# A three-pass split matrix feed-forward: TensorE's eleven column pairs written out, and four buffers for the split down weights

**Profile.** The page is one execution under the profiler, slowest core; times in us unless marked ns, Lnnn a source line. Parts: engine busy times, 40 slices in busy tenths (PEclk is TensorE's granted clock), DMA queues, the critical chain, the costliest instruction groups (busy, mean ns, idle before and its releaser), DMA issues.

```text
span 2881.0 us, 40660 instructions
## 1 busy us (share of the span) xinstructions
PE 2540.8 (88%) x16047; PEld 2390.4 (83%) x16047; DVE 1222.1 (42%) x2814; ACT 621.4 (22%) x1097; POOL 901.7 (31%) x557
## 2 busy tenths in 40 slices
PE   5999999999976889999797439788799999999996
PEld 3999999999975689999554326788699999999995
DVE  1322222222233889999754652343512322222224
ACT  4211111111013432322454204100411111111113
POOL 1623222222214113988000520422542222222220
PEclk6999999999987999999997657899899999999998
DMA  3111111111021124543241110610121111111101
GB/s 103 59 45 45 58 44 44 45 45 45 16 96 41 52 74 132 184 159 110 104 156 53 30 16 3 227 52 15 52 67 44 45 45 45 45 45 45 45 16 59
DMA packets 183645, 187.44 MB, mean 65 GB/s; under 512 B 18612, under 2 KB 164264, under 8 KB 180888
## 3 DMA queue, kind: packets, MB, share of 16 engines
q1 hardware_dynamic: 163432, 131.06, 15.3%
q0 software_dynamic: 2944, 35.65, 3.4%
q10 hardware_dynamic: 17120, 18.52, 1.9%
HBM read 157.99 MB, written 25.78 MB: 64 GB/s over the span
## 4 chain that ended last, share of the span: by engine, by line
PE 43%; DVE 11%; issue 8%; POOL 4%; ACT 3%; DMA 0%; SPq 0%; DVEq 0%; ACTq 0%; POOLq 0%
PE ps L232 17%; PE ps L248 9%; PE ps L1896 3%; PE ps L1882 3%; PE ps L606 3%; DVE x_T L788 3%; PE ps L897 1%; PE ps L1631 1%; PE ps L885 1%; DVE selection_moves L776 1%; POOL normed_split L110 1%; DVE x_T L1648 1%; PE ps L84 1%; ACT probs L975 1%; PE ps L910 1%
## 5 line engine op out<-in xcount | busy, mean ns | idle before, releaser
L232 PE MATMUL ps<-normed_split,f_weights_split 128*128 128x344 f32 x6336 | 1014.8, 322 | 25.2 <-issue 13.1
L232 PEld LDWEIGHTS ps<-normed_split,f_weights_split 128*128 128x128 f32 x6336 | 1009.8, 190 | 28.1 <-issue 14.5
L248 PE MATMUL ps<-f_hidden_split,f_down_split 128*128 128x344 f32 x3168 | 504.4, 320 | 11.9 <-issue 11.9
L248 PEld LDWEIGHTS ps<-f_hidden_split,f_down_split 128*128 128x128 f32 x3168 | 501.4, 189 | 12.5 <-issue 12.5
L279 DVE TENSOR_TENSOR f_hidden<-f_silu,ps 128x344 f32<-128x344 f32 x132 | 67.7, 513 | 875.4 <-PE ps L232 866.9
L606 PE MATMUL ps<-normed_split,in_weights_split 128*128 128x344 f32 (+1 forms) x2520 | 414.6, 326 | 22.1 <-POOL normed_split L110 13.6
L606 PEld LDWEIGHTS ps<-normed_split,in_weights_split 128*128 128x128 f32 (+1 forms) x2520 | 404.8, 190 | 28.9 <-POOL normed_split L110 14.3
L289 DVE SCALAR_TENSOR_TENSOR x_T<-ps,x_T 128x344 f32<-128x344 f32 x528 | 272.9, 517 | 231.8 <-PE ps L248 231.7
L196 POOL TENSOR_TENSOR f_hidden_split<-f_hidden,f_hidden_split 128x344 fp32r<-128x344 f32 x132 | 122.8, 930 | 593.2 <-DVE f_hidden_split L282 593.2
L202 POOL TENSOR_TENSOR f_down_split<-f_down_raw,f_down_split 128x1024 fp32r<-128x1024 f32 x44 | 104.3, 2390 | 436.2 <-ACT f_down_split L166 436.2
L188 POOL TENSOR_TENSOR f_weights_split<-f_weights_raw,f_weights_split 128x1024 fp32r<-128x1024 f32 x88 | 210.3, 2411 | 81.0 <-ACT f_weights_split L150 81.0
(11 more groups left out here) (317 smaller groups left out, 2268.4 us busy)
## 6 DMA issues: line engine op xcount, KB each, us to landing
f_weights_raw<-in_w_gate SPq DMA_DIRECT2D x44, 512.0 KB, 3.9
f_weights_raw<-in_w_up SPq DMA_DIRECT2D x44, 512.0 KB, 4.3
f_down_raw<-in_w_down SPq DMA_DIRECT2D x44, 512.0 KB, 3.5
in_weights_raw<-in_w_in SPq DMA_DIRECT2D x34, 512.0 KB, 3.9
gates_T<-projected ACTq DMA_DIRECT2D x16, 516.0 KB, 4.0
gates<-gates_T SPq DMA_DIRECT2D x16, 516.0 KB, 4.6
x_meanwhile<-x_T SPq DMA_DIRECT2D x1, 4128.0 KB, 14.7
x_T<-x_meanwhile SPq DMA_DIRECT2D x1, 4128.0 KB, 17.9
```

The source lines that it names most:

```text
L232: mm = nc.tensor.matmul(m.ps[:, NCH * half + c, :CH], m.wh[:, 2 * e + half, a, k * P:(k + 1) * P], m.xn[:, k, b, cols(c)], start=(k == 0 a ...
L248: mm = nc.tensor.matmul(m.ps[:, 6 + n % 2, :CH], m.dh[:, e, a, o * P:(o + 1) * P], m.hh[:, 2 * par + e, b, cols(c)], start=(e == 0 and t = ...
```

**Timings so far.**

| what | us |
|---|---|
| median of 3 runs | 2874.92 |
| the profiled execution, its own time | 2882.76 |
| its span in the profile | 2881.0 |
| TensorE matmuls busy in the span | 2540.8 |
| GpSimd busy | 901.7 |
| ScalarE busy | 621.4 |

**Task.**

```python
def rmsnorm(x, g):
    xf = x.astype(jnp.float32)
    y = xf * lax.rsqrt(jnp.mean(xf * xf, axis=-1, keepdims=True) + NORM_EPS)
    return (y * g.astype(jnp.float32)).astype(x.dtype)

def swiglu(x, w_gate, w_up, w_down):
    return (jax.nn.silu(x @ w_gate) * (x @ w_up)) @ w_down

# D_MODEL = 1024, D_FF = 2816; 1032 tokens
x = x + 0.5 * swiglu(rmsnorm(x, g_ffn1[l]), w1_gate[l], w1_up[l], w1_down[l])
...   # attention, state space scan, gates, output projection
x = x + 0.5 * swiglu(rmsnorm(x, g_ffn2[l]), w2_gate[l], w2_up[l], w2_down[l])
```

**Patch.** TensorE's program of a feed-forward has no loop any more: pairs 1 to 9 are written out one after the other. The split down weights get four buffers in place of two, used by even and by odd pairs in turn; ScalarE waits, before it fills one, for the down product of two pairs before instead of the pair before. ScalarE's loop now takes the pairs 2 to 9, with pairs 0, 1 and 10 outside. The loops of the other engines and all sizes stay. `m.dh` takes 16 KB more of each partition.

```diff
--- before.py
+++ after.py
@@ -158,28 +158,28 @@
                 act.wait_ge(s.mul, s.was.mul + NCH * (f - 1) + c + 1)
             nc.scalar.activation(m.sg[:, c, :], m.ps[:, c, :CH], ACT.Silu).then_inc(s.silu, 1)
 
-    def split_down(p, used=True):
+    def split_down(p, par):
         for e in range(2):
             act.wait_ge(s.draw[e], s.was.draw + 16 * (p + 1))
-            if used:
-                act.wait_ge(s.down, s.was.down + NCH * KD * p)
-            nc.scalar.activation(m.dh[:, e, 0, :], m.dr[:, e, :], ACT.Copy).then_inc(s.dhi, 1)
-
-    def pair(p, e0_used=True, last=False):
+            if not (isinstance(p, int) and p < 2):
+                act.wait_ge(s.down, s.was.down + NCH * KD * (p - 1))
+            nc.scalar.activation(m.dh[:, 2 * par + e, 0, :], m.dr[:, e, :], ACT.Copy).then_inc(s.dhi, 1)
+
+    def pair(p, par, e0_used=True, last=False):
         f = 2 * p
         for e in range(2):
             if not (last and e):
                 for half in range(2):
                     ffn_act_split(nc, act, m, s, f + e + 1, (e + 1) % 2, half, e0_used or e)
             silu(f + e, e0_used or e)
-        split_down(p, e0_used)
-
-    pair(0, False)
-    with act.Fori(0, (NPAIR - 1) // 2 - 1) as i:
-        pair(2 * i + 1)
-        pair(2 * i + 2)
-    pair(NPAIR - 2)
-    pair(NPAIR - 1, last=True)
+        split_down(p, par)
+
+    pair(0, 0, False)
+    pair(1, 1)
+    with act.Fori(0, (NPAIR - 3) // 2) as i:
+        pair(2 * i + 2, 0)
+        pair(2 * i + 3, 1)
+    pair(NPAIR - 1, 0, last=True)
 
 
 def ffn_pool_split(nc, pool, m, s, f, e, half):
@@ -196,11 +196,11 @@
             nc.gpsimd.tensor_tensor(m.hh[:, slot, 1, cols(c)], m.hf[:, c, :],
                                     m.hh[:, slot, 0, cols(c)].bitcast(F32), ALU.subtract).then_inc(s.hlo, 1)
 
-    def split_down(p):
+    def split_down(p, par):
         for e in range(2):
             pool.wait_ge(s.dhi, s.was.dhi + 2 * p + e + 1)
-            nc.gpsimd.tensor_tensor(m.dh[:, e, 1, :], m.dr[:, e, :],
-                                    m.dh[:, e, 0, :].bitcast(F32), ALU.subtract).then_inc(s.dlo, 1)
+            nc.gpsimd.tensor_tensor(m.dh[:, 2 * par + e, 1, :], m.dr[:, e, :],
+                                    m.dh[:, 2 * par + e, 0, :].bitcast(F32), ALU.subtract).then_inc(s.dlo, 1)
 
     def pair(p, par, last=False):
         for e in range(2):
@@ -208,7 +208,7 @@
                 for half in range(2):
                     ffn_pool_split(nc, pool, m, s, 2 * p + e + 1, (e + 1) % 2, half)
             hidden(2 * p + e, 2 * par + e)
-        split_down(p)
+        split_down(p, par)
 
     pair(0, 0)
     with pool.Fori(0, (NPAIR - 1) // 2 - 1) as i:
@@ -245,7 +245,7 @@
                     pe.wait_ge(s.acc, s.was.acc + NCH * KD * p + n - 1)
                 for e in range(2):
                     for t, (a, b) in enumerate(PASSES):
-                        mm = nc.tensor.matmul(m.ps[:, 6 + n % 2, :CH], m.dh[:, e, a, o * P:(o + 1) * P],
+                        mm = nc.tensor.matmul(m.ps[:, 6 + n % 2, :CH], m.dh[:, 2 * par + e, a, o * P:(o + 1) * P],
                                               m.hh[:, 2 * par + e, b, cols(c)],
                                               start=(e == 0 and t == 0), stop=(e == 1 and t == 2))
                 mm.then_inc(s.down, 1)
@@ -255,15 +255,10 @@
     gate_up(2, 0)
     gate_up(3, 1)
     down(0, 0, False)
-    gate_up(4, 0)
-    gate_up(5, 1)
-    down(1, 1)
-    with pe.Fori(0, (NPAIR - 3) // 2) as i:
-        for q in range(2):
-            f = 4 * i + 2 * q + 6
-            gate_up(f, 0)
-            gate_up(f + 1, 1)
-            down(2 * i + q + 2, q)
+    for p in range(1, NPAIR - 1):
+        gate_up(2 * p + 2, 0)
+        gate_up(2 * p + 3, 1)
+        down(p, p % 2)
     down(NPAIR - 1, 0)
 
 
@@ -336,7 +331,7 @@
     m.wh = sb(f"{name}_weights_split", [P, 4, 2, KD * P], F32R)
     m.wr = sb(f"{name}_weights_raw", [P, 2, KD * P])
     m.hh = sb(f"{name}_hidden_split", [P, 4, 2, T], F32R)
-    m.dh = sb(f"{name}_down_split", [P, 2, 2, D], F32R)
+    m.dh = sb(f"{name}_down_split", [P, 4, 2, D], F32R)
     m.dr = sb(f"{name}_down_raw", [P, 2, D])
     m.sg = sb(f"{name}_silu", [P, NCH, CH])
     m.hf = sb(f"{name}_hidden", [P, NCH, CH])
```

**After the run.** The edit saved 1.3% of the run time.

| | before, us | after, us |
|---|---|---|
| median | 2875.68 (4 runs, 2863.15 to 2882.35) | 2836.10 (4 runs, 2828.15 to 2842.94) |
| the profiled execution, its own time | 2882.76 | 2828.15 |
| its span | 2881.0 | 2826.4 |
| first feed-forward, first gate product to last down product | 773.80 | 756.74 |
| second feed-forward | 777.28 | 756.77 |

The ratio of the times is 0.9866, 95% interval 0.9821 to 0.9912: 1.3% faster. The last three lines are read off TensorE's timeline, from the first start of a feed-forward matmul to the end of its last. The feed-forwards became 17.1 + 20.5 = 37.6 us shorter, close to the 39.6 us between the medians.

What follows compares the result with a forecast made beforehand. TensorE was taken to bound both feed-forwards, so only its holes count: 21.4 us at jumps plus 15.3 us at the last down products, together 36.7 us. 2874.9 - 36.7 = 2838.2 us, 8 times in 10 within 2824 to 2856 us.

Steps and rivals of the forecast that it cites:

- The holes at the jumps: TensorE's gate and up matmuls, where its loop jumps back: straight code should lose all five holes, 13.1 + 5 x 1.65 = 21.4 us.
- What the jump costs: TensorE's loop in the feed-forwards: a 2.79 us hole after a jump, then 1.65 us of slow matmuls; five of six jumps.
- The last hole: Between the last two down products, waiting for the single buffer set's refill: a second set gains 11.9 + 2 x 1.7 = 15.3 us.
- Nothing added for ScalarE and GpSimd: Mid-stage in the feed-forwards: earlier refills free both engines sooner, but TensorE doesn't wait for them there, so no gain added.
- The strongest way to the other side: Straight program's code arrives late: 4.4 us holes at all 20 borders between pairs, 88 us, giving 2926 us; slower by over 1%: 0.06.

**Why the prediction was right.**

**The main cause.** TensorE is the limit in both feed-forwards, and the change took out its only holes between the first down product and the end of the stage: five at the jumps back of a loop over two column pairs, and one in each feed-forward ahead of the last down product. With both gone the feed-forwards took 756.74 and 756.77 us, not 773.80 and 777.28: 37.6 us less, where 36.7 us were forecast, and the medians fell by 39.6 us (2875.7 to 2836.1 us; 2838 forecast). That the median came within 2 us of the forecast is in part luck, as the runs of the changed kernel lie between 2828 and 2843 us; the feed-forwards are the better test.

- *The holes at the jumps, 21.4 us.* The prediction took 13.1 us of idle time named "issue" and 1.65 us of slow matmuls behind each of five. From before to after, the gate and up matmuls lost just these 13.1 us of idle time and 8.2 us of busy time. With TensorE's program written out and one set of down weight buffers as before, the feed-forwards became 20.1 us shorter. That the holes belong to the jumps, and aren't ScalarE's refill of the split down weights that starts in the same microsecond, was shown from both sides: in that kernel the refill stayed where it was and the holes were gone; with four buffers and TensorE's loop kept, the refill was out of the way and four holes of 2.66 to 2.98 us stayed.
- *What the jump costs.* The prediction spoke of the jump alone, and there it was too simple: with 84 jumps back over bodies of 48 matmuls the feed-forwards took the 756.7 us of the straight program. Over bodies of 864 matmuls (two pairs; 9 holes at 12 jumps in two kernels) and of 1728 (four pairs; 2 holes at 2 jumps) a hole costs 4.1 to 5.6 us, 4.5 us in the mean, slow matmuls included. The Trainium skill, page "Runtime: NRT & Kernel Launch", section "Instruction fetch mechanics", says that a taken branch whose target isn't in the current window of two pages of code has to wait for a fetch. By that rule short bodies are free and long ones aren't; the runs agree for the short ones and for 11 of the 14 long jumps, and no run shows the fetch itself.
- *The last hole, 15.3 us.* The source was named rightly: the refill of the one set of split down weights, 5.8 us by its rows, against a hole of 5.98 us. With four buffers and the loop kept, that hole was gone; with one set and TensorE's program written out, it stood at 5.97 us. So it isn't the loop's exit. The size was right as well: from before to after the down matmuls lost 11.9 us of idle and 3.4 us of busy time. With the program written out and one set of buffers the same hole is worth 8.8 us in each feed-forward and not 7.7, since 2.7 us of slow matmuls follow it there, not 1.7.
- *Nothing added for ScalarE and GpSimd*, whose refills now start earlier. Right. GpSimd's 436.2 us of idle time ahead of the down splits went to zero, and the only part of it that reached the end was the last split of each feed-forward.
- *The strongest way to the other side* was holes in a long straight program, 4.4 us at each of 20 borders between pairs. None came: from the first down product to the last the rows of 288 and 144 matmuls follow each other for 658 us, with 45.6 and 22.8 us each.
- *The profiles say more than the change did.* They are 54.6 us apart. The 17 us beyond the feed-forwards lie in stages that the change doesn't touch, and 13 of them in one chain of matmuls of the state space stage, which ran at half of TensorE's clock in the one profile and mostly at the full clock in the other. The changed kernel profiled again had it at half clock too, and that stretch was 13.8 us longer (1213.2 against 1199.4 us). A sum by stages was needed to keep them out.

Left open: whether a hole at a long jump is the loading of code, and why three of the twelve jumps over two pairs had none. In the kernel before, the first jump of the first feed-forward was free and the same jump of the second one wasn't; with four buffers and the loop kept, the third jump of the first feed-forward was free as well.

**What to carry to other kernels.**

Where an engine is the limit and its idle time is named "issue", look at where in its program the holes stand: at the jump back of a long loop body (864 matmuls or more) they cost 4.1 to 5.6 us each here, and the straight program had none; a jump back over 48 matmuls was free. The same word also hid a plain wait for a buffer's refill, found by adding up the refill's own rows (5.8 us) and comparing that with the hole (5.98 us). A refill that waits for the buffer's last reader cost TensorE time only where two readers follow each other, once in each feed-forward; the nine other refills that waited in each, up to 26 us long, cost TensorE nothing.

**What the runs showed of the hardware.**

- Holes of only 2.5 to 3.0 us were followed by slow matmuls: at ten of eleven such holes the next 288 took 1.5 to 1.7 us more than 45.55 us, at the eleventh 2.8 us. Behind each of the eleven the granted clock was 0.50 to 0.55 of full speed in the first or the second stretch of 2 us, which is all or most of it at the lower level, 1.2 GHz. In the kernel with four buffers and TensorE's loop kept, behind the hole that ended at 534.01 us (window in us, its length, busy us and count of PE, PEld, DVE, ACT and POOL, then the granted clock as a share of full speed, DMA share and GB/s):

```profile
534.01:536.01 2.00, 2.00 (x11) 2.00 (x12) 0.00 (x0) 0.00 (x0) 0.00 (x0) 0.84 0.04 8
536.01:538.01 2.00, 2.00 (x9) 2.00 (x8) 0.00 (x0) 0.00 (x0) 0.00 (x0) 0.50 0.00 0
538.01:542.01 4.00, 4.00 (x25) 4.00 (x24) 0.00 (x0) 0.46 (x1) 0.00 (x0) 0.90 0.00 0
```

  The granted clock goes from 2.4 to 1.2 GHz and comes back, for a loss of 1.65 us. Behind this hole the clock is still high at first (0.84 over 2 us) and falls while the matmuls run; behind two others of the same kernel it is 0.50 from the start. Beside 2.66 us of idle time the loss adds over a half to the price of the hole, in rows that show no idle time at all.
- The same chain of small matmuls in the state space stage took 22.4 us or 35.4 us from the first to the last start in two runs of one kernel: 275 ns or 421 ns for a matmul, at a granted clock of 0.86 or 0.50 over its first 22 us. That is 13 us, a third of what this change is worth.
- Register addresses for TensorE's moving operand and output, 2142 register instructions in all, were free: the feed-forwards took 756.7 and 756.8 us with them and without them.
